# Order of VectorE's work and the bank waits of TensorE in the fast turns of a projection

## The diff under test

In `fast_body` of VectorE the eight convolutions, which stood before and between the P2 joins, are spread over the whole turn: one after the P2 WIDE join, one after the P5 WIDE join, one each before the P7 joins, two and one around the P4 WIDE join, and the last after the P4 SLIM join. The sums for P5 and P4 are reordered, with the P3 WIDE join ahead of the SLIM ones. In `fast_body` of TensorE the first three blocks of a turn wait for all steps of the turn before (`tm_kept`), where each waited for its own bank.

```diff
-            right_order = [(WIDE, 2), (SLIM, 2), (WIDE, 1), (SLIM, 1), (WIDE, 3), (SLIM, 3), (WIDE, 4), (SLIM, 4)]
+            right_order = [(WIDE, 2), (SLIM, 2), (WIDE, 1), (SLIM, 1), (WIDE, 3), (WIDE, 4), (SLIM, 3), (SLIM, 4)]
...
-                    dve.wait_ge(right_made, g * 8 - 8 + right_order.index((pair, 3 if n == 4 else 2)) + 1)
+                    dve.wait_ge(right_made, g * 8 - 8 + right_order.index((pair, n - 1 if n == 4 else 2)) + 1)
...
-                for f in range(5):
-                    convolve(b, other, f)
                 join(g, (P2, WIDE), 0, 0, 0, tm_kept, P1)
-                convolve(b, other, 5)
-                convolve(b, other, 6)
+                convolve(b, other, 0)
                 join(g, (P2, SLIM), 0, 0, 0, tm_kept, P1)
-                convolve(b, other, 7)
                 join(g, (P6, WIDE), 1, 0, 0, joined, P1)
...
                 join(g, (P5, WIDE), 1, 1, 0, joined, P6)
-                make_right(g, WIDE, 3)
+                convolve(b, other, 1)
                 join(g, (P5, SLIM), 1, 1, 0, joined, P6)
                 make_left(g, par, 3)
-                make_right(g, SLIM, 3)
+                make_right(g, WIDE, 3)
                 keep_step(g, (1, 3))
                 make_right(g, WIDE, 4)
+                join(g, (P3, WIDE), 0, 1, 1, tm_kept, P5)
+                make_right(g, SLIM, 3)
                 make_right(g, SLIM, 4)
-                join(g, (P3, WIDE), 0, 1, 1, tm_kept, P5)
                 join(g, (P3, SLIM), 0, 1, 1, tm_kept, P5)
                 dve.wait_ge(tm_kept, g * NT + kept_order.index((P3, SLIM)) + 1)
                 keep_gates(g, 0)
+                convolve(b, other, 2)
                 join(g, (P7, WIDE), 1, 1, 1, tm_kept, P5)
                 join(g, (P7, WIDE), 1, 0, 0, joined, P6)
+                convolve(b, other, 3)
                 join(g, (P7, SLIM), 1, 1, 1, tm_kept, P5)
                 join(g, (P7, SLIM), 1, 0, 0, joined, P6)
                 mod.add(dve, g + 1, 1, psT[:, 1, :])
+                convolve(b, other, 4)
+                convolve(b, other, 5)
                 join(g, (P4, WIDE), 1, 0, 0, tm_kept, P7)
+                convolve(b, other, 6)
                 join(g, (P4, SLIM), 1, 0, 0, tm_kept, P7)
+                convolve(b, other, 7)
                 dve.wait_ge(tm_kept, g * NT + NT)
                 keep_gates(g, 1)
...
-                right_of = {P6: 1, P5: 3, P4: 7}
+                right_of = {P6: 1, P5: 3, P4: 6}
...
-                    if u < NB and late(g, 2):
-                        wait_taken(pe, g - 1, STEPS[u - NB])
-                    elif u < NB:
+                    if u < NB:
                         pe.wait_ge(tm_kept, g * NT)
...
-                            pe.wait_ge(right_made, g * 8 - 8 + right_of[i] + pair)
+                            pe.wait_ge(right_made, g * 8 - 8 + right_of[i] + pair * (2 if i == P4 else 1))
```

## The program it belongs to

```python
def mixer_inputs(h, w_in, b_gates, conv_qk, q_norm_w, k_norm_w):
    B, N, _ = h.shape
    offs = np.cumsum(IN_SPLITS)[:-1].tolist()
    aq, ak, av, mq, mk, mv, mo, gates = jnp.split(h @ w_in, offs, -1)
    aq = rmsnorm(aq.reshape(B, N, N_KV_HEADS, N_HEADS // N_KV_HEADS, HEAD_DIM), q_norm_w)
    ak = rmsnorm(ak.reshape(B, N, N_KV_HEADS, HEAD_DIM), k_norm_w)
    av = av.reshape(B, N, N_KV_HEADS, HEAD_DIM)
    mqk = jax.nn.silu(short_conv(jnp.concatenate([mq, mk], -1), conv_qk))
    ...

def short_conv(u, w):          # CONV_W = 3
    n = u.shape[1]
    r = CONV_W // 2
    up = jnp.pad(u, ((0, 0), (r, r), (0, 0)))
    out = up[:, 0:n] * w[0]
    for j in range(1, CONV_W):
        out = out + up[:, j:j + n] * w[j]
    return out
```

## Baseline

| | |
|---|---|
| time, median of 3 runs | 3930.45 us (3929.97 to 3930.91) |
| the profiled execution | 3930.45 us, span 3928.8 us |
| TensorE busy over the span | 3630.3 us (92%) |
| VectorE busy | 2567.3 us (65%) |
| ScalarE busy | 1555.1 us (40%) |
| the join's wait for the product's matmuls (L763 for L1045), 138 to 680 us | 109.7 us, 63 times |

### Its profile

How to read it: one execution, slowest core, us unless ns; L and a number is a source line. 1 busy time by engine, 2 the same in 40 slices (tenths; PEclk the granted TensorE clock), 3 DMA queues, 4 the chain that set the end, 5 groups by cost and what they waited for, 6 DMA issues and landing times. The chain is left out here.

```text
span 3928.8 us, 65526 instructions
## 1 busy us (share of the span) xinstructions
PE 3630.3 (92%) x22978; PEld 2406.4 (61%) x22996; DVE 2567.3 (65%) x4779; ACT 1555.1 (40%) x3431; POOL 683.2 (17%) x802
## 2 busy tenths in 40 slices
PE   6999999699898978999998899998999999599998
PEld 4667777455584434878786677765666555354444
DVE  1567666565597764787876487785333566688886
ACT  1112221356563432212121467664333223277775
POOL 0000000100172320212221010110000132322222
PEclk8999999899999988999999899998999999699999
DMA  6122222222525578666764221224240143598974
GB/s 248 67 93 84 76 87 87 73 79 83 147 100 194 181 252 317 209 222 208 229 201 144 80 65 61 64 71 121 64 133 17 38 152 118 210 332 269 329 242 101
DMA packets 227214, 574.61 MB, mean 146 GB/s; under 512 B 28155, under 2 KB 100987, under 8 KB 211119
## 3 DMA queue, kind: packets, MB, share of 16 engines
q1 hardware_dynamic: 177742, 395.92, 28.8%
q0 software_dynamic: 49248, 175.79, 15.2%
HBM read 433.59 MB, written 137.93 MB: 145 GB/s over the span
## 5 line engine op out<-in xcount | busy, mean ns | idle before, releaser
L4988 DVE COPY moe_bu<-moe_wu 128x1024 f32 x480 | 298.7, 697 | 39.0 <-issue 17.5
L4875 PE MATMUL moe_psU<-moe_bu,shared_weights 128*32 128x256 f32 x3840 | 293.8, 381 | 0.2 <-issue 0.2
L4875 PE MATMUL moe_psU<-moe_wu,shared_weights 128*32 x1280 | 292.5, 381 | 1.1 <-DVE moe_bu L4988 1.1
L4204 PE MATMUL inp_psU<-shared_weights,inp_w 128*128 128x256 f32 x1024 | 231.8, 382 | 1.8 <-ACT shared_weights L3940 1.8
L4204 PEld LDWEIGHTS inp_psU<-shared_weights,inp_w 128*128 128x128 f32 x1024 | 195.0, 192 | 34.7 <-issue 9.2
L4944 ACT ACTIVATE moe_bd<-moe_wd 128x1024 f32 x200 | 198.1, 1048 | 28.9 <-PE moe_psD L4897 28.9
L4875 PEld LDWEIGHTS moe_psU<-moe_wu,shared_weights 128*32 128x32 f32 x1280 | 134.3, 110 | 108.3 <-issue 9.7
L1036 PE MATMUL inp_psU<-inp_hT,inp_w 128*128 128x256 f32 x896 | 196.6, 379 | 0.6 <-DVE inp_tm L844 0.6
L1036 PEld LDWEIGHTS inp_psU<-inp_hT,inp_w 128*128 128x128 f32 x896 | 169.2, 190 | 23.5 <-issue 1.0
L1534 DVE TENSOR_SCALAR_CACHE_REDUCE att_junk<-att_psS,att_snk 128x640 f32<-128x640 f32 x128 | 108.1, 882 | 108.8 <-PE att_psS L1453 108.8
L3215 POOL DMA_INDIRECT x<-moe_y,moe_at_out x32 | 69.6, 2176 | 480.3 <-DVE moe_y L3499 440.1
(11 more groups left out here) (811 smaller groups left out, 8797.3 us busy)
## 6 DMA issues: line engine op xcount, KB each, us to landing
moe_wu<-in_w_up SPq DMA_DIRECT2D x32, 2048.0 KB, 9.0
moe_d_w<-in_w_down SPq DMA_DIRECT2D x16, 2048.0 KB, 13.3
moe_wd<-in_w_down SPq DMA_DIRECT2D x32, 1024.0 KB, 11.0
moe_u_w<-in_w_up SPq DMA_DIRECT2D x15, 2048.0 KB, 14.1
mod_w<-in_w_ada SPq DMA_DIRECT2D x24, 1024.0 KB, 11.3
inp_mod_w<-in_w_mod SPq DMA_DIRECT2D x16, 1024.0 KB, 5.1
xn<-out_xn POOLq DMA_DIRECT2D x32, 512.0 KB, 4.7
shared_weights<-in_w_gate SPq DMA_DIRECT2D x8, 2048.0 KB, 9.3
```

The costliest lines, as they stand in the source:

```text
L4204: mm = pe.matmul(psU[:, m % 2, u % 2 * G:(u % 2 + 1) * G], w[:, k, TM2_W + u * P:TM2_W + (u + 1) * P], hT[:, par, k, :], start=(k == 0), s ...
L4875: mm = pe.matmul(psU[c, f, 0:2 * P], xT[:, p, k, c], w, start=(k == 0), stop=(k == KD - 1), tile_position=(0, g * LOT))
L4988: ins = dve.tensor_copy(bu[:, g - 1, f, c, :].rearrange("p k n -> p (k n)").unsqueeze(1), wu[:, bass.ds(slots[g - 1], 1), f, c, :].rearran ...
```

## Forecast, written ahead of the run

TensorE was taken to bound the fast turns. Six seams of 2.4 us (14.4 us) plus about 1.8 us ahead of the context turn gave +16 us: 3946.5 us, range 3940 to 3953.

## Measured

Change in run time: +0.61%.

The kernel after takes 3955.65 us (median of 4 runs, 3951.99 to 3958.58) where the kernel before takes 3930.68 us (median of 4, 3929.97 to 3933.29): 1.0061 of the time before, 95% interval 1.0044 to 1.0080. It is slower, by 25 us where 16 were forecast, and it lies 2.7 us above the upper end of the range. The profiled execution took 3952.9 us, its span is 3951.3 us.

A forecast was written before the change was run, and what follows sets the result against it.

The forecast's parts named there:

- TensorE bounds the fast turns: In the first projection's seven fast turns, about 77 us each, TensorE is busy 71.00 of 71.00 us and bounds the time.
- VectorE's waiting for products is slack: In the fast turns, VectorE's 109.7 us of waiting is slack; spreading the eight convolutions into it can shorten almost nothing.
- The reordered right-hand operands: Within a fast turn, they would still be ready before P4 wants them; no size given.
- the seam between turns: The next turn's first block waits for P4's SLIM join, behind convolutions: 14.4 us at six seams, 1.8 before the context turn.
- The size of the wait: At each of six seams between fast turns, TensorE stands still from 446.3 to 448.7 us, 2.4 us.
- The chain from the P7 WIDE joins to the last join: On VectorE at a turn's end: four convolutions at 1.31 us plus 2.56 us, 7.8 us, ending near 448.7 us.
- No further wait: Beyond the seams, the delayed Silu and first evacuation would make TensorE wait no more; TensorE wants that bank after 10.5 us.
- ScalarE's delayed Silu: The last convolution delays the convolved rows' Silu and ScalarE's first evacuation; TensorE wants that bank only after three blocks, 10.5 us.
- strongest way to the other side: Convolutions overlap neighbouring joins; only the join is waited for, 0.7 us at six seams: 3934.7 us; within 0.2% had 0.12.

## Review

### Why the prediction had the direction right and the size wrong

**TensorE bounds the fast turns, and VectorE's waiting for products is slack: right.** Before, TensorE was busy for 71.00 of 71.00 us of a fast turn's time, and no part of the change made a turn shorter than its 77.15 us. The reordered right-hand operands were in time too: P4's first product started at 447.09 us with no idle time before it. The join's wait for products even grew, from 109.7 to 132.4 us, and the longest single wait from 3.9 to 8.1 us. The longer turns are not the reason: with TensorE's waits put back alone, where a turn lasts 77.15 us as before, it was 132.4 us too. VectorE's wait for ScalarE's copies fell from 39.1 to 13.5 us there. So the waiting went from one place to another; it was not used up.

**The main cause is the seam between turns: right, and shown.** The forecast was that the first block of a turn would wait for the last join of the turn before. Two edits act together. TensorE's first block now waits for the last join of the turn before, and that join stands behind convolutions. TensorE stands still for 1.90 to 2.00 us at each of seven seams, where the kernel before had none at six of them and 0.61 us at the seventh. With TensorE's waits put back alone (VectorE's new order kept) the kernel took 3936.7 us, 1.0010 of before; with TensorE's new wait alone (VectorE's old order kept) 3939.2 us, 1.0018. Both together cost 25 us, about twice the 12 us that the two parts sum to. While the first block waits for its own bank only, a late last join costs nothing at the six seams between fast turns; while the joins come early, waiting for the last one costs 0.5 to 0.6 us of idle time. With one convolution moved from ahead of the last join to behind it the wait was 0.8 us and the time 3941.5 us; with more ahead of the last join the wait was 5.0 us and the time 3989.3 us. The time follows the place of that one join. TensorE's other waits in the projection were the same in the kernels before and after (0.6, 1.1, 2.6 and 3.4 us), so no further wait came with VectorE's new order.

**The size of the wait: 2.4 us forecast, 1.9 idle and about 2.2 in cost; a little too long.** The chain from the P7 WIDE joins to the last join (four convolutions, four joins, one add) was summed as 7.8 us; in the trace it ran from 446.86 to 454.26 us, 7.4 us, as neighbouring instructions overlap a little. TensorE had ended at 452.4 us. In cost, the seven turns grew by 2.06, 2.17, 2.17, 2.17, 2.25, 2.25 and 1.47 us, without the slow stretches told of below, 14.5 us against 16.2 forecast. A wait cost 0.3 us more than its idle time: with the new wait and the old order a turn was 0.8 us longer at 0.52 us of idle time. Before, the block had started 0.17 us ahead of the modelled end of the product before it, and it was 0.1 us shorter. The forecast counted from that old start (446.3 us), so the cost is what its 2.4 us stands against.

**"No further wait" was taken to mean no further cost: this step failed.** ScalarE's delayed Silu indeed made TensorE wait for nothing; the first fm copy came at 460.31 us, ahead of the fourth block. But the forecast was the length of the waits and nothing else, +16 us: the sum had no term for TensorE's clock, and gave no reason for leaving it out. In the kernel after, the clock had been 1.00 through the turn, TensorE stood still for 1.9 to 2.0 us, and behind three of seven such waits the first block took 1.7 us more at a granted clock of 0.81 to 0.86, which means a part of it at the lower of the two levels, 1.2 in place of 2.4 GHz. That is 5.0 us at the seams. Another 1.7 us came behind a wait of 2.6 us inside the context turn, which makes 6.7 us in the profiled execution. This last part is not shown to come from the change: the kernel before has the same wait, and the block was slow in four of the six kernels traced, among them one with VectorE's old order, and not in the kernel with one convolution moved behind the last join. For the blocks at the seams, the kernels that differ only in the place of the last join, or in the wait for it, tie them to the length of the wait: behind 14 waits of 0.5 to 0.9 us no block was slow; behind eight waits of 1.9 to 2.0 us three were; behind seven waits of 5.0 to 5.1 us all were, each by 2.1 to 2.8 us. With the waits taken away at six seams the slow blocks went from there too. The Trainium skill, page "TensorE: Matmul & The Clock Gate", section "HAM oscillation — how this bites in real kernels", describes such a pattern for waits on a DMA: after the wait the next tile starts at the lower clock, and this is paid at every tile. The trace agrees at 5 us of wait, where all seven blocks were slow; at 2 us it happens at some seams and not at others, and what decides between them is not shown.

**What is accounted for.** In the profiled executions: 14.5 us of turns grown by waits + 6.7 us at the lower clock = 21.2 us, the growth of the projection (21.3 us). Ahead of it the kernel after was 2.2 us faster, and behind it 3.5 us slower, about 2.9 of it in the last stage, which the change does not touch: there TensorE's busy time was equal (500.1 and 500.5 us) over 520 and 523 us. No run isolates that, and it stays open. It does not follow the edits: against the one trace of the kernel before, the five other kernels traced took 0.8 to 4.1 us less ahead of the fast turns and 1.8 to 5.9 us more behind the projection, the most with TensorE's waits put back and the least with the 5 us waits. So I don't put it down to the change. Of the 25 us between the medians the traces thus account for 22.5. The median of the kernel after lies 2.8 us above its profiled execution; slow blocks behind more of the seven seams could make that, which was not observed. Without the 6.7 us at the lower clock the two traces would differ by 15.8 us, close to the +16 us forecast, but in part by luck: the waits cost 1.7 us less than forecast, and 1.3 us came from outside the projection.

**The forecast's strongest way to the other side** was that only the join itself would be waited for, about 0.7 us at six seams. That is what the old order of VectorE with the new wait gave, 0.5 to 0.6 us, and there it made 1.0018; in the kernel as changed the convolutions did stand ahead of the joins.

### What to carry to other kernels

Ask of each piece of work put into an engine's slack whether a join, a copy or another release for the bounding engine comes behind it in the same queue, and how long after its product that release then comes; the sum of all waits of the engine does not tell where its slack lies. Coarsening a wait (all banks for one bank) and reordering the work behind the thing waited for should be costed together: here each alone cost 5 to 7 us, and both 25.
